# Moving the prompt's compression, half of the first keys and the cache copies between the stages of a hybrid decoder step

## Chip, core and metric

The kernel is one program on one core of a Trainium2 chip. The metric is the time of one execution on the device in microseconds, as the median of several runs. A difference of about 0.2% is what this measurement can tell from none.

## What is computed

One inference step of a two-layer decoder trunk in float32, for a prompt of 256 tokens and for 8 sequences of a sample with 8 new tokens each, over a past of 2048 tokens (320 columns of activations in all, T). Model width 2048, head size 128.

```python
def even_layer(x, ...):
    z = rms_norm(x, norm_g) @ w_in
    q, k, v, ga, glu, gb = split_cols(z, ...)
    o_a = dilated_attention(q, kv_full, ...)            # 3 groups of 8 heads: windows 128, 512, 2048, steps 1, 4, 16
    o_b, new_conv = conv_module(glu, conv_hist, ...)
    mix = concatenate([o_a * silu(ga), o_b * silu(gb)])
    return x + mix @ w_out, new_hists, new_conv

def compress(x, pos, w1, b1, w2):                       # blocks of 32 rows at a stride of 16
    blocks = concatenate([ch[:, :-1], ch[:, 1:]], axis=2) + pos[None, None, :, None, :]
    h = silu(einsum('bnlgd,lde->bnge', blocks, w1) + b1)
    return einsum('bnge,ed->bngd', h, w2)

def odd_layer(x, ...):
    z = rms_norm(x, norm_g) @ w_in
    o = nsa_attention(...)                              # compressed, selected and sliding branches, 16 heads
    return x + (o * silu(gp)) @ w_out, rows, win
```

A last rms_norm follows. Besides the activations, the new window buffers of the dilated attention are outputs (out_a_s: per sequence the old rows moved up by 8, and 8 new rows at the end), and so are the last rows of the prompt (out_a_p), the new rows of the sparse attention and its window.

## The kernel before

The program has five stages, one after the other (PHASES). At the end of each every engine drains, all meet at a barrier, POOL clears the stage's semaphores (Scope.__exit__, L2797), and the next stage begins. Tiles of one stage live in its scope; tiles placed "at top" in a slot, and lasting tiles and semaphores, outlive it.

1. block_even_in: the even layer's input projection (13 groups of 512 output columns, class Proj) and the convolution module. A group of Proj takes its weights in four quarters of 1024 KB that SP loads (L305); ACT casts each to a high half (w_hi, L399), DVE makes the low half (w_lo, L455), and PE multiplies high and low halves with 320 columns (L337, L343). `wide` is a tile of this stage for the convolution's last weights.
2. block_attend_a: dilated attention. Per sequence SP loads keys (ka0, ka1, and ka2 in two pieces, L1054) and values (va, L1060), 2048 KB a piece but for the first of 512 KB; PE turns the keys (L1179) and multiplies them with queries and weights with values. A piece of the next sequence's keys is issued once PE has turned those under it. Prompt heads run beside this. Before the last store of ot, SP loads four quarters of the next stage's first weights early (load_early, L1398, tile w_even_next).
3. block_even_out_odd_in: output projection of the even layer (Proj `out`, 4 groups, residual xT), then input projection of the odd one (Proj `proj`, 11 groups). The input of `out` is mix times gate, each in four parts (class Mix, L1413 to L1425). SP ends with the 16 raw pages of the first sequence and the gates. POOL sends the squares, the load of the compression's weights, and one piece of the cache copies behind each quarter (`send`).
4. block_attend_c: sparse attention. Ahead come the compression's position products (L1506, L1509: 64 products of one column, whose parts are summed by L1516) and the prompt's 64 taps (L2023, 30 columns each), beside eight groups of turns of the first sequence's raw pages (L2429). Then `body(-1)` compresses the first sequence (L2439), and the prompt's second products stand in it (L2030, L2032). A loop over the 8 sequences follows, and at its end the prompt's 16 heads (prompt.heads), with one piece of the cache copies per head on POOL (L1980) and behind these 54 transfers of rows (L1986 for out_a_p, L1988 for the last 8 rows of out_a_s).
5. block_final: output projection of the odd layer and the last norm.

The copies of the old cache rows (DRAM to DRAM) are cut into 176 pieces of about 1 MB, and a table says how many each of the four stages 1, 3, 4 and 5 sends:

```python
PIECES = [88, 60, 12, 16]
```

What PE does at stage 4's start:

```python
                for i in range(2):
                    cmp.pos_products(pe, ob, i)
                for j in range(NRK):
                    prompt.taps(pe, j // 4, j % 4 * 8, 8)
                    turn_raw(0, j)
                body(-1, attend=False)
```

## Time and profile before

| what | value |
| --- | --- |
| time, median of 3 runs (range) | 2502.92 us (2501.77 to 2503.25) |
| the profiled execution: time, span | 2496.51 us, 2494.9 us |
| its mean granted clock | 0.951 |
| busy: PE, DVE, ACT, POOL | 91%, 51%, 29%, 14% of the span |
| transfers | 686.18 MB, mean 275 GB/s |
| first instruction of stages 2, 3, 4, 5 | 858.22, 1205.72, 1683.35, 2347.79 us |

The profiled execution stands 6.4 us below the median. Times in the rows are microseconds from the span's start, means of one instruction nanoseconds. The granted clock is the share of full speed of TensorE: 1.00 is 2.4 GHz and 0.50 is 1.2 GHz. The share of DMA is the mean busy share of the core's 16 DMA engines. An instruction with fp32 data on PE is recorded in two passes, so 8 products are 16 records. PEld is PE's load of weights, SPq the issue of transfers by SyncE. In a timeline the brackets at a row's end give how long the engine stood idle before it, and what ended that.

### The profile page before, as it was taken

To read this page: it belongs to the slowest core of one execution; us is meant where nothing else is said; L and a number is where in the kernel's file an instruction comes from. 1 tells how busy PE (TensorE), PEld (TensorE's weight loads), DVE (VectorE), ACT (ScalarE), POOL (GpSimd) and SP (SyncE) were. 2 spreads that over 40 slices of the span, in tenths; PEclk is the share of its full clock that TensorE was granted. 3 is DMA by queue.
4 is the path that set the end of the run, shared out by engine and by line. 5 is a ranking of instruction groups with operands and counts; after the bars stand their busy time and mean duration, and the time that the engine had idled before them with its cause. 6 is when DMAs were issued, how large, how long until landed. Compare 5 with 4: busy or idle time off the path is not lost. (4 is left out here: it accounts for less than half of the span.)

```text
span 2494.9 us, 49279 instructions
## 1 busy us (share of the span) xinstructions
PE 2273.5 (91%) x18768; PEld 2084.3 (84%) x18768; DVE 1277.1 (51%) x2341; ACT 731.7 (29%) x1061; POOL 343.9 (14%) x570
## 2 busy tenths in 40 slices
PE   8999999999999579988699999969999999967497
PEld 7999999999899557867699999968888888756397
DVE  4337799976457334433355438621333344457343
ACT  5222222223123123322233233211333333234233
POOL 1001100000000122221054010003000000001322
PEclk9999999999999779989799999987999999989698
DMA  8887898888589699999978999884556555545695
GB/s 279 310 297 277 278 312 313 308 301 298 205 314 349 198 390 367 394 398 377 331 288 287 320 349 366 307 296 110 192 194 194 180 168 169 204 137 178 231 345 188
DMA packets 248066, 686.18 MB, mean 275 GB/s; under 512 B 34009, under 2 KB 67329, under 8 KB 244847
## 3 DMA queue, kind: packets, MB, share of 16 engines
q1 hardware_dynamic: 196560, 398.77, 47.0%
q0 software_dynamic: 25920, 251.03, 27.6%
q10 hardware_dynamic: 25472, 34.81, 3.8%
q8 instruction: 78, 1.28, 0.2%
q14 instruction: 36, 0.29, 0.0%
HBM read 631.32 MB, written 250.80 MB: 354 GB/s over the span
## 5 line engine op out<-in xcount | busy, mean ns | idle before, releaser
L337 PE MATMUL zb<-xh,w_hi 128*128 128x320 f32 x1664 | 494.8, 310 | 5.5 <-ACT w_hi L399 3.0
L337 PE MATMUL zb<-xl,w_hi 128*128 128x320 f32 x1664 | 492.0, 309 | 0.0
L399 ACT CAST w_hi<-w 128x2048 fp32r<-128x2048 f32 x103 | 196.4, 1910 | 485.1 <-PE zb L337 259.1
L337 PEld LDWEIGHTS zb<-xh,w_hi 128*128 128x128 f32 x1664 | 314.6, 189 | 8.1 <-issue 5.4
L337 PEld LDWEIGHTS zb<-xl,w_hi 128*128 128x128 f32 x1664 | 313.4, 188 | 0.2
L455 DVE TENSOR_TENSOR w_lo<-w,w_hi 128x2048 fp32r<-128x2048 f32 x104 | 238.4, 2294 | 55.4 <-ACT w_hi L399 53.9
L343 PE MATMUL zb<-xh,w_lo 128*128 128x320 f32 x1664 | 260.9, 308 | 0.0
L2439 PE MATMUL spc<-xtc,cmp_w 128*128 128x254 f32 x1024 | 252.3, 383 | 0.7 <-ACT xtc L2369 0.7
L343 PEld LDWEIGHTS zb<-xh,w_lo 128*128 128x128 f32 x1664 | 248.3, 187 | 0.2 <-DVE w_lo L455 0.2
L337 PE MATMUL zc<-xh,w_hi 128*128 128x320 f32 x704 | 208.3, 311 | 1.5 <-DVE xT L464 1.4
L337 PE MATMUL zc<-xl,w_hi 128*128 128x320 f32 x704 | 207.6, 310 | 0.0
L2439 PEld LDWEIGHTS spc<-xtc,cmp_w 128*128 128x128 f32 x1024 | 182.3, 191 | 22.4 <-issue 4.2
L399 ACT CAST w_hi<-w_even_next 128x2048 fp32r<-128x2048 f32 x58 | 110.5, 1906 | 238.7 <-PE zc L337 101.4
L455 DVE TENSOR_TENSOR w_lo<-w_even_next,w_hi 128x2048 fp32r<-128x2048 f32 x60 | 143.0, 2388 | 45.9 <-ACT w_hi L399 45.7
L1179 PE MATMUL kps<-ident,ka 128*128 128x128 f32 x832 | 122.4, 294 | 35.3 <-DMA ka<-in_cache_a_kv 34.4
L2369 ACT COPY xtc<-spc 128x512 f32<-128x512 f32 x128 | 74.9, 585 | 255.3 <-PE spc L2429 255.3
L1179 PEld LDWEIGHTS kps<-ident,ka 128*128 128x128 f32 x832 | 97.2, 149 | 57.1 <-issue 46.0
L1150 DVE COPY ktt<-kps 128x512 f32<-128x512 f32 x104 | 71.9, 692 | 124.1 <-PE kps L1179 124.1
L337 PEld LDWEIGHTS zc<-xh,w_hi 128*128 128x128 f32 x704 | 132.6, 188 | 2.1 <-issue 2.0
L337 PEld LDWEIGHTS zc<-xl,w_hi 128*128 128x128 f32 x704 | 132.6, 188 | 0.1
L624 POOL DMA_DIRECT2D out<-in_cache_a_kv x88 | 43.1, 490 | 603.7 <-PE zb L337 603.7
L469 DVE TENSOR_TENSOR z<-zb,rx 128x320 f32<-128x320 f32 x104 | 50.2, 497 | 141.5 <-PE zb L343 136.1
(443 smaller groups left out, 3722.9 us busy)
## 6 DMA issues: line engine op xcount, KB each, us to landing
out<-in_cache_a_kv POOLq DMA_DIRECT2D x144, 960.0 KB, 6.5
w<-in_w_in_even SPq DMA_DIRECT2D x104, 1024.0 KB, 8.1
ka<-in_cache_a_kv SPq DMA_DIRECT2D x24, 2048.0 KB, 23.2
va<-in_cache_a_kv SPq DMA_DIRECT2D x24, 2048.0 KB, 25.6
w_even_next<-in_w_in_odd SPq DMA_DIRECT2D x44, 1024.0 KB, 8.0
raw<-in_cache_c_kv SPq DMA_DIRECT2D x128, 256.0 KB, 4.2
sel<-in_cache_c_kv SPq DMA_DIRECT2D x128, 256.0 KB, 5.9
out<-in_cache_a_kv POOLq DMA_DIRECT2D x32, 1008.0 KB, 5.2
```

Of the source, the lines that this page charges most:

```text
L337: ins = pe.matmul(self.banks[c][:, 0:T], self.hi[:, q % 2, j, c * P:(c + 1) * P], x[:, q * self.kq + j, :], start=(q == 0 and j == 0 and m ...
L343: ins = pe.matmul(self.banks[c][:, 0:T], self.lo[:, q, j, c * P:(c + 1) * P], self.xh[:, q * self.kq + j, :], start=False, stop=(q == self ...
L399: act.copy(self.hi[:, q % 2, :, :], self.wt[:, q % 4, :, :]).then_inc(self.hi_ready, 1)
L455: dve.tensor_tensor(self.lo[:, q, :, :], self.wt[:, q, :, :], self.hi[:, q % 2, :, :], ALU.subtract).then_inc(self.lo_ready, 1)
L469: dve.tensor_tensor(self.z[:, c, :], self.banks[c][:, 0:T], self.scale, ALU.mult).then_inc(self.z_ready, 1)
L624: pool.dma_start(*pieces[sent + n]).then_inc(copied, 16)
L1150: copy(ktt[:, q % 4, :], kps[q % 2][:, :]).then_inc(sem, 1)
L1179: ins = pe.transpose(kps[q % 2][:, j * P:(j + 1) * P], kt[g][:, r, h * HD:(h + 1) * HD], k.ident[:, :])
L2369: act.copy(xt[:, 2 * kv:2 * kv + 2, :, chunks:chunks + 2 * n].rearrange("p g l (u n) -> p u (g l) n", n=n), xr[:, :].rearrange("p (u c n) ...
L2439: ins = pe.matmul(hb[i][:, 0:CG * NCS], cmp.w1[:, i, l, :], xt[:, 2 * i:2 * i + 2, l % CS, l // CS:l // CS + NCS], start=(l == 0), stop=(l ...
```

## The change

- Half of the first sequence's keys (the two pieces of ka2) is loaded by SP at the end of stage 1, once `wide` is no longer read; ka2 lies where `wide` lay. Stage 2's first load of keys issues the other two pieces only.
- The early load of the next stage's weights in stage 2 goes (the place at the top is taken), and Proj `out` loads its first group itself.
- The prompt's compression (position products, taps, hidden layer, second products) moves from stage 4's start and body(-1) to stage 3's end, into class Compress; its tiles take the place of the gate weights' halves.
- Stage 3 sends no pieces in its last two groups. In stage 4 the rows of out_a_s and two pieces go out with each of the sequences 1 to 7 (POOL's loop is unrolled for it), the rest behind the loop, and the prompt's heads have six pieces beside them and no rows behind them.

The core of the diff:

```diff
-PIECES = [88, 60, 12, 16]
+PIECES = [88, 52, 20, 16]
...
-        wide = k.sb("wide", [P, KB * WB])
+        wide = k.at_top(0, "wide", [P, KB * WB])
+        k.ka2 = k.at_top(0, "ka2", [P, NQ, NH * HD])
+        k.ka2_in = [k.lasting_sem(f"ka2_in{i}") for i in range(2)]
...
                 proj.sync(sp, lambda q: load_x(q) if q else None)
+                sp.wait_ge(o_ready, KB)
+                for i in range(2):
+                    sp.dma_start(k.ka2[:, 4 * i:4 * i + 4, :], tile_src(k, 2, 4 * i, 4 * i + 4, 0, 0)).then_inc(k.ka2_in[i], 16)
...
-        k.w_even_next = k.at_top(0, "w_even_next", [P, 4, KT // 4, GW]), [k.lasting_sem(f"w_even_in{q}") for q in range(4)]
-        kt = [k.sb("ka0", [P, 1, NH * HD]), k.sb("ka1", [P, 4, NH * HD]), k.sb("ka2", [P, NQ, NH * HD])]
+        kt = [k.sb("ka0", [P, 1, NH * HD]), k.sb("ka1", [P, 4, NH * HD]), k.ka2]
...
-        k_in = [k.sem(f"ka_in{i}") for i in range(4)]
+        k_in = [k.sem(f"ka_in{i}") for i in range(2)] + k.ka2_in
...
-                    for n, (g, lo, hi) in enumerate(pieces):
+                    for n, (g, lo, hi) in enumerate(pieces[:2] if first else pieces):
...
-                load_early(sp, k.w_out_even, *k.w_even_next)
...
+    def taps(self, pe, i):
+        pe.wait_ge(self.xp_ready, 4)
+        for l in range(CB):
+            ins = pe.matmul(self.hidden[i][:, 0:CG * NCP], self.w1[:, i, l, :],
+                            self.xp[:, 2 * i:2 * i + 2, l % CS, l // CS:l // CS + NCP], start=(l == 0), stop=(l == CB - 1))
+        ins.then_inc(self.h_done, 1)
...
+                sp.wait_ge(gl_done, 1)
+                sp.wait_ge(proj.z_stored, 16 * 10)
+                cmp.tokens(sp)
...
-                    for q in range(4):
-                        send(proj, g, q)
+                    if g < proj.n_groups - 2:
+                        for q in range(4):
+                            send(proj, g, q)
...
+                pool.wait_ge(gl_done, 1)
+                pool.memset(zero[:, :], 0.0).then_inc(cmp.zeroed, 1)
...
+                pe.wait_ge(cmp.small, 64)
+                pe.wait_ge(cmp.loaded, 64)
+                for i in range(2):
+                    cmp.pos_products(pe, nbank, i)
+                cmp.taps(pe, 0)
+                cmp.sum_parts(pe, nbank)
+                cmp.taps(pe, 1)
+                cmp.second_products(pe)
...
+                cmp.permute(dve)
+                cmp.dve(dve, nbank)
+                for i in range(2):
+                    cmp.hidden_layer(dve, i)
+                cmp.keep(dve)
```

In stage 4:

```diff
-                with pool.Fori(1, NB) as b:
+                def old_rows(b):
+                    for g, (w, _) in enumerate(GROUPS):
+                        for kv in range(2):
+                            c = kv * QKV + g * NH * HD
+                            pool.dma_start(k.out_a_s[g][b, w - NQ:w, kv, :, :].rearrange("t h d -> t (h d)"),
+                                           k.kv[NP + b * NQ:NP + (b + 1) * NQ, c:c + NH * HD]).then_inc(old_out, 16)
+
+                pieces = stage_pieces(k, 2)
+                for b in range(1, NB):
                     fill_q(b)
                     rows_of(b)
+                    old_rows(b)
+                    for piece in pieces[2 * b - 2:2 * b]:
+                        pool.dma_start(*piece).then_inc(copied, 16)
                 prompt.queries(pool)
                 rows_of(0)
+                old_rows(0)
+                for g, (w, _) in enumerate(GROUPS):
+                    keep = min(w, NP)
+                    for kv in range(2):
+                        c = kv * QKV + g * NH * HD
+                        pool.dma_start(k.out_a_p[g][:, kv, :, :].rearrange("t h d -> t (h d)"), k.kv[NP - keep:NP, c:c + NH * HD]).then_inc(old_out, 16)
                 for dst, c0, c1 in ((k.out_rows_p, 0, 4 * CKV), (k.out_win_p, 4 * CKV, 6 * CKV)):
                     pool.dma_start(dst.rearrange("t c g d -> t (c g d)"), k.kv2[0:NP, c0:c1]).then_inc(rows_out, 16)
                 pool.dma_start(k.out_rows_s.rearrange("b t c g d -> (b t) (c g d)"), k.kv2[NP:T, 0:4 * CKV]).then_inc(rows_out, 16)
-                prompt.rows(pool)
+                prompt.rows(pool, pieces[2 * NB - 2:], copied)
                 pool.wait_ge(rows_out, 16 * (2 * NB + 3))
+                pool.wait_ge(old_out, 16 * 2 * NG * (NB + 1))
+                pool.wait_ge(copied, 16 * PIECES[2])
...
                         if n in TURNS_AT:
                             turn(b, TURNS_AT[n])
 
-                for i in range(2):
-                    cmp.pos_products(pe, ob, i)
                 for j in range(NRK):
-                    prompt.taps(pe, j // 4, j % 4 * 8, 8)
                     turn_raw(0, j)
                 body(-1, attend=False)
                 pe.wait_ge(small_in, 128)
```

PE at stage 3's end and stage 4's start. Names: rc and ob are banks, cmp_w and xpp weights and tokens of the prompt's compression, raw a page. Before:

```order
L373 MATMUL rc<-ident,z 128x128 x8
L373 MATMUL rc<-ident,z 64x128 x4
L1565 UNCONDITIONAL_BRANCH
L2420 UNCONDITIONAL_BRANCH
L1506 MATMUL ob<-cmp_zero 128x256
L1509 MATMUL ob<-cmp_w,cmp_pos 1x128 x64
L2023 MATMUL spc<-xpp,cmp_w 128x30 x8
L2429 MATMUL spc<-ident,raw 128x128 x4
L2023 MATMUL spc<-xpp,cmp_w 128x30 x8
```

And now:

```order
L373 MATMUL rc<-ident,z 128x128 x8
L373 MATMUL rc<-ident,z 64x128 x4
L1556 MATMUL nc<-cmp_zero 128x256
L1559 MATMUL nc<-cmp_w,cmp_pos 1x128 x64
L1523 MATMUL zc<-xpp,cmp_w 128x30 x32
L1566 MATMUL nc<-ones,cmp_parts 128x1 x2
L1523 MATMUL zc<-xpp,cmp_w 128x30 x32
L1542 MATMUL zc<-hhp,cmp_w 128x30
L1544 MATMUL zc<-cmp_w,hhp 15x128 x2
L1620 UNCONDITIONAL_BRANCH
L2443 UNCONDITIONAL_BRANCH
L2452 MATMUL spc<-ident,raw 128x128 x32
```

The branches mark the stage's end. The prompt's compression stands ahead of it, and the eight groups of raw turns stand together behind it.

SP from stage 2's last loads to stage 3's first (va: values, mt and gate: the stages' exchange in DRAM). Before:

```order
L1060 DMA va<-in_cache_a_kv 128x1024
L1060 DMA va<-in_cache_a_kv 128x4x1024 x3
L1065 DMA vnew<-kv 8x1024 x3
L1398 DMA w_even_next<-in_w_out_even 128x4x512 x4
L1077 DMA mt<-ot_sa 128x8x64
L1038 UNCONDITIONAL_BRANCH
L1566 UNCONDITIONAL_BRANCH
L1568 DMA gcol<-in_norm_odd 128x16
L1413 DMA mix<-mt 128x4x320
L1413 DMA gate<-gate 128x4x320
L1413 DMA mix<-mt 128x4x320
```

And now:

```order
L1066 DMA va<-in_cache_a_kv 128x1024
L1066 DMA va<-in_cache_a_kv 128x4x1024 x3
L1071 DMA vnew<-kv 8x1024 x3
L1082 DMA mt<-ot_sa 128x8x64
L1044 UNCONDITIONAL_BRANCH
L1621 UNCONDITIONAL_BRANCH
L1623 DMA gcol<-in_norm_odd 128x16
L1418 DMA mix<-mt 128x4x320
L1418 DMA gate<-gate 128x4x320
L305 DMA w_9351<-in_w_out_even 128x4x512
L1418 DMA mix<-mt 128x4x320
L1418 DMA gate<-gate 128x4x320
```

The four quarters ahead of the last store are gone, and each pair of mix and gate has a quarter of weights behind it. Ahead of this, SP's last two transfers of stage 1 are the pieces of ka2, and its first keys in stage 2 are two transfers.

POOL from the end of stage 4's loop over the sequences (kv, z: the exchange in DRAM; in_cache_a_kv is the source of the pieces). Before:

```order
L1975 DMA qpa_c<-z 128x8x256 x2
L2331 DMA out<-in_cache_c_win 16x16128
L2333 DMA out<-kv 8x512
L2342 DMA out<-kv 256x1024
L2342 DMA out<-kv 256x512
L2343 DMA out<-kv 64x1024
L1980 DMA out<-in_cache_a_kv 16x16128 x12
L1986 DMA out<-kv 128x1024
L1988 DMA out<-kv 8x1024 x8
```

And now, from the last sequence's rows on:

```order
L2348 DMA out<-kv 8x1024 x6
L2357 DMA out<-in_cache_a_kv 16x16128 x2
L2044 DMA qpa_c<-z 128x8x256 x2
L2339 DMA out<-in_cache_c_win 16x16128
L2341 DMA out<-kv 8x512
L2348 DMA out<-kv 8x1024 x6
L2365 DMA out<-kv 128x1024 x2
L2365 DMA out<-kv 256x1024 x4
L2367 DMA out<-kv 256x1024
L2367 DMA out<-kv 256x512
L2368 DMA out<-kv 64x1024
L2049 DMA out<-in_cache_a_kv 16x16128 x6
```

The rows of out_a_s stand with their sequence (6 transfers) together with two pieces; behind the loop only the six rows of the prompt are left, and six pieces.

## Rows read from the trace of the kernel before

**Rows 1.** The page, busy time of each engine.

```profile
PE 2273.5 (91%) x18768; PEld 2084.3 (84%) x18768; DVE 1277.1 (51%) x2341; ACT 731.7 (29%) x1061; POOL 343.9 (14%) x570
```

**Rows 2.** Windows at stage 1's end: stretch, length, engines busy, granted clock, DMA share, GB/s.

```profile
811.00:820.00 9.00, 9.00 (x67) 8.99 (x65) 8.66 (x8) 5.37 (x5) 0.49 (x1) 1.00 0.88 300
820.00:845.00 25.00, 21.78 (x151) 21.25 (x149) 13.95 (x14) 3.45 (x4) 2.40 (x4) 1.00 0.52 171
```

**Rows 3.** PE's waits in stage 2: us in total, times, longest.

```profile
PE kps L1179 <- DMA ka<-in_cache_a_kv: 34.4, 7, 6.7
...
PE ops L1231 <- DMA va<-in_cache_a_kv: 8.7, 4, 3.6
```

**Rows 4.** Window in the middle of stage 2, columns as in rows 2.

```profile
990.00:1150.00 160.00, 145.61 (x2604) 120.11 (x2603) 65.92 (x167) 46.22 (x91) 37.67 (x65) 0.95 1.03 394
```

**Rows 5.** Timeline of SP, stage 2's end: start, length, line, instruction, count.

```profile
1169.52 5.61 SPq L1060 DMA_DIRECT2D va<-in_cache_a_kv  x4
...
1177.38 13.17 SPq L1398 DMA_DIRECT2D w_even_next<-in_w_out_even  x4
1198.39 0.38 SPq L1077 DMA_DIRECT2D mt<-ot_sa  x1
1205.72 0.34 SPq L1568 DMA_DIRECT2D gcol<-in_norm_odd  x1
```

**Rows 6.** Timeline of PE, stage 3's end and stage 4's start.

```profile
1661.59 1.53 PE L373 MATMUL rc<-ident,z 128*128 128x128 f32 x12 [0.58 <-DVE z L469]
1683.71 1.22 PE L1506 MATMUL ob<-cmp_zero 128*128 128x256 f32 x2 [20.58 <-POOL cmp_zero L2307]
1684.86 6.14 PE L1509 MATMUL ob<-cmp_w,cmp_pos 128*1 128x128 f32 x128
1690.93 1.97 PE L2023 MATMUL spc<-xpp,cmp_w 128*128 128x30 f32 x16
1692.74 0.63 PE L2429 MATMUL spc<-ident,raw 128*128 128x128 f32 x4
...
1698.26 3.46 PE L2023 MATMUL spc<-xpp,cmp_w 128*128 128x30 f32 x16
...
1719.94 2.06 PE L2439 MATMUL spc<-xtc,cmp_w 128*128 128x254 f32 x4 [0.67 <-ACT xtc L2369]
...
1725.52 0.50 PE L1516 MATMUL ob<-ones,cmp_parts 128*128 128x1 f32 x4
```

**Rows 7.** Windows in stage 4, columns as in rows 2.

```profile
1697.00:1724.00 27.00, 26.33 (x119) 25.21 (x119) 0.00 (x0) 4.09 (x7) 6.42 (x13) 0.50 0.10 24
1760.00:2160.00 400.00, 398.09 (x3088) 323.99 (x3086) 157.04 (x362) 123.85 (x257) 15.70 (x42) 1.00 0.57 184
```

**Rows 8.** Timeline of SP, stage 4's end, start of stage 5.

```profile
2302.80 27.25 SPq L1969 DMA_DIRECT2D mt<-qpa_c  x6
2347.79 0.36 SPq L1767 DMA_DIRECT2D gcol<-in_final_norm  x1
```

**Rows 9.** Timeline of DVE in stage 3's first 45 us.

```profile
1212.02 1.49 DVE L1418 TENSOR_TENSOR mix<-mix,gate 128x1280 f32<-128x1280 f32 x1 [13.65 <-DMA gate<-gate]
...
1245.88 2.25 DVE L464 TENSOR_TENSOR xT<-xT,zc 128x320 f32<-128x320 f32 x4 [7.83 <-PE zc L343]
```

**Rows 10.** Timeline of PE, first instruction of stage 3.

```profile
1216.63 0.60 PE L337 MATMUL zc<-gate_lo,w_hi 128*128 128x320 f32 x1 [18.75 <-DVE mix_lo L1420]
```

**Rows 11.** The page's costliest groups, ACT's copy of turned raw rows.

```profile
L2369 ACT COPY xtc<-spc 128x512 f32<-128x512 f32 x128 | 74.9, 585 | 255.3 <-PE spc L2429 255.3
```

**Rows 12.** Timeline of POOL, from the sixth piece to stage 4's end.

```profile
2258.43 0.49 POOL L1980 DMA_DIRECT2D out<-in_cache_a_kv  x1 [6.70 <-PE ob L2061]
...
2300.98 0.52 POOL L1986 DMA_DIRECT2D out<-kv  x1
...
2324.28 3.99 POOL L1988 DMA_DIRECT2D out<-kv  x8
```

More of the change, by code:

```diff
@@ new lines, in hidden_exp, with hidden_layer @@
+    def hidden_exp(self, act, i):
+        act.wait_ge(self.h_done, i + 1)
+        wait(act, self.hh_ready, i)
+        act.activation(self.he[:, :], self.hidden[i][:, 0:CG * NCP], ACT.Exp, bias=self.nbias[:, i:i + 1], scale=-1.0).then_inc(self.h_exp, 1)
+    def hidden_layer(self, dve, i):
+        link = Chain(dve, self.h_chain, 2 * i)
+        dve.wait_ge(self.h_exp, i + 1)
+        link(dve.tensor_scalar(self.he[:, :], self.he[:, :], 1.0, None, ALU.add))
+        link(dve.reciprocal(self.he[:, :], self.he[:, :]))
+        dve.scalar_tensor_tensor(self.hh[:, i, :], self.hidden[i][:, 0:CG * NCP], self.bias[:, i:i + 1], self.he[:, :],
+                                 ALU.add, ALU.mult).then_inc(self.hh_ready, 1)
@@ new lines, in second_products, with keep @@
+    def second_products(self, pe):
+        pe.wait_ge(self.hh_ready, 2)
+        pe.matmul(self.second_k[:, 0:CG * NCP], self.w2[:, 0, :], self.hh[:, 0, :], start=True, stop=True)
+        for g in range(CG):
+            ins = pe.matmul(self.second_v[0:NCP, g * HD:(g + 1) * HD], self.hh[:, 1, g * NCP:(g + 1) * NCP], self.w2[:, 1, :], start=True, stop=True)
+        ins.then_inc(self.w2_done, 1)
+    def keep(self, dve):
+        dve.wait_ge(self.w2_done, 1)
+        dve.tensor_copy(self.prompt_k[:, :], self.second_k[:, 0:CG * NCP]).then_inc(self.kept, 1)
+        dve.tensor_copy(self.prompt_v[:, :], self.second_v[0:NCP, :]).then_inc(self.kept, 1)
@@ L1559, in block_even_out_odd_in @@
         x = Scaled(k, "2", xT, gcol, nbank)
-        out = Proj(k, "2", k.w_out_even, mixed.hi, mixed.lo, banks, [(4, 0, 0, None)], residual=xT, slot=0, early=k.w_even_next)
+        out = Proj(k, "2", k.w_out_even, mixed.hi, mixed.lo, banks, [(4, 0, 0, None)], residual=xT, slot=0)
         GP0, GP, Q0, Q, R0, R = range(6)
@@ L1899 @@
 NSC = O_C + NCS
-Prompt = namedtuple("Prompt", "tokens loads tables stores queries rows hidden_exp act taps second heads compressed permute hidden_dve keep dve")
+Prompt = namedtuple("Prompt", "loads tables stores queries rows act heads dve")
 def prompt_c(k, cmp, tiles, sps, tps, ops, raw_free, banks_free):
-    q_all, xk, kk, v, tab, q, xp, sc, cmask, gr, hh, he, kc, vc, pt, pc, st = tiles
+    q_all, kk, v, tab, q, sc, cmask, gr, kc, vc, pt, pc, st = tiles
     ot = q_all
-    hidden = (sps[1][:, 512:1024], tps[0])
-    second_k, second_v = tps[1][:, 0:P], tps[1][:, P:P + CKV]
-    xp_ready, in_, kv_in, gates_in, rows_out = k.sem("pc_xp_ready"), k.sem("pc_in"), k.sem("pc_kv_in"), k.sem("pc_gates_in"), k.sem("rows_a_out")
-    h_done, h_exp, hh_ready, w2_done, kc_ready = (k.sem(n) for n in ("hp_done", "hp_exp", "hhp_ready", "w2p_done", "kcp_ready"))
+    kv_in, gates_in = k.sem("pc_kv_in"), k.sem("pc_gates_in")
     loaded = [k.sem(f"pc_loaded{u}") for u in range(CG)]
@@ L2017, in act @@
         steps(act, step)
-    def taps(pe, i, lo, n):
-        if i == 0 and lo == 0:
-            pe.wait_ge(xp_ready, 4)
-        for l in range(lo, lo + n):
-            ins = pe.matmul(hidden[i][:, 0:CG * NCP], cmp.w1[:, i, l, :],
-                            xp[:, 2 * i:2 * i + 2, l % CS, l // CS:l // CS + NCP], start=(l == 0), stop=(l == CB - 1))
-        if lo + n == CB:
-            ins.then_inc(h_done, 1)
-    def second(pe):
-        pe.wait_ge(hh_ready, 2)
-        pe.matmul(second_k[:, 0:CG * NCP], cmp.w2[:, 0, :], hh[:, 0, :], start=True, stop=True)
-        for g in range(CG):
-            ins = pe.matmul(second_v[0:NCP, g * HD:(g + 1) * HD], hh[:, 1, g * NCP:(g + 1) * NCP], cmp.w2[:, 1, :], start=True, stop=True)
-        ins.then_inc(w2_done, 1)
     def heads(pe):
@@ L2155, in dve @@
         steps(dve, step)
-    return Prompt(tokens, loads, tables, stores, queries, rows, hidden_exp, act, taps, second, heads, kc_ready, permute, hidden_dve, keep, dve)
+    return Prompt(loads, tables, stores, queries, rows, act, heads, dve)
 def block_attend_c(nc, k):
@@ L2165, in block_attend_c @@
         cmp = k.compress
-        cmp.start()
         raw = k.raw
@@ L2572, in body @@
                                 turn_raw(b + 2, n // 2 - NRK)
-                            if not attend and n == 2:
-                                cmp.sum_parts(pe, ob)
                             if n == 26:
                                 second_k(b + 1)
-                            if not attend and n == 28:
-                                prompt.second(pe)
                         if not attend:
```

103 lines of the change are left out of this document (35 added, 68 removed).

## The prediction

> **What bounds the kernel now.** I read the page's busy times first: TensorE (PE) is busy 2273.5 us of the span [rows 1], so no edit gains anything unless it takes work off PE or closes one of the stretches in which PE stands. The slices and the waits put those stretches in stage 2, which waits for its keys, and at the four boundaries between stages. So I went on to the windows of each of these places, to PE's waits in stage 2, and to the timelines of PE, SyncE (SP), VectorE (DVE) and GpSimd (POOL) at each boundary.
>
> Stage 1's last 34 us leave transfer time free. The DMA engines carry 300 GB/s from 811 to 820 us and 171 GB/s from 820 to 845, with PE at full clock on weights that are already in the core [rows 2]. Stage 2 is the opposite: PE waits 34.4 us for keys and 8.7 us for values [rows 3], while the DMA engines are full, share 1.03 at 394 GB/s [rows 4]. Whatever is carried less there comes off the time, up to those 43 us. At its end SP issues the last values, then four pieces of the next stage's weights, then the store of the result, and stage 3's first instruction follows 7.3 us behind that store [rows 5]. At 1663 us PE has done the last turns of stage 3, and works again at 1683.7 [rows 6]. Stage 4's loop over sequences is PE bound: 398.09 of 400 us busy, DMA share 0.57 [rows 7]. At stage 4's end 17.7 us pass from SP's last store (issued by 2330.05) to the next stage's first instruction [rows 8].
>
> **The change, part by part.** Gains have a minus. Profiled execution before: 2496.5 us, 6.4 below the median of the runs, 2502.9.
>
> *1. Half of the first keys in stage 1.* Two transfers of 2048 KB, 4.19 MB, are issued once the buffer under them is free, behind SP's last weights at about 811. Free capacity from there to 845 is about 394 less 300 GB/s for 9 us and 394 less 171 for 25 us, 6.4 MB [rows 2, 4], so they fit. What they can disturb is the last stores of stage 1. Below: 0. Above: half a megabyte still ahead of these stores, and its share in them, 3 us. I take +0.5, nearest to what the free capacity says.
>
> *2. Stage 2 carries 4.19 MB less.* Its first sequence issues two key transfers, not four, so values and every later load come earlier. At 394 GB/s this is 10.6 us [rows 4]. It is worth that only while PE has waits left to give: 43.1 us of them [rows 3], so all of it. The early weights (w_even_next, another 4.19 MB, issued from 1177.4) leave too. They ride beside the last values (issued 1169.5 to 1175.1) and beside the last store; I put the values 2.5 us and the store 1 us earlier. Sum -14.1. Ends: -8 (the later sequences keep part of their waits because POOL's own loads pace them) and -17 (the tail gives half of the early weights' own 10.6). By the Trainium skill, "DMA: Bandwidth & Descriptors", section "Bandwidth", loads from HBM are bound by about 358 GB/s of a core, which would price the first 4.19 MB at 11.7 us; the trace disagrees, with 394.
>
> *3. Stage 3 starts without weights in the core.* In before, eight loads of mix and gate, 5.24 MB, follow the stage's first instruction of 1205.7 [rows 5], DVE multiplies the first pair at 1212.0 [rows 9] and PE starts at 1216.6 [rows 10]. Now 9.43 MB are issued in turn, each weight quarter behind its pair. The first quarter has 1.31 MB ahead of it, so 2.36 MB at 394 GB/s are 6.0 us, and with the 5.9 us that the first pair needed from its issue, some of it latency, it is in at 1214.5 at the soonest; ACT's cast and the chain of products then give a PE start near 1219, +2.5. The residual xT, added by DVE at 1245.9 [rows 9], and group 1's weights land later; +1 for those. Sum +3.5. Ends: 0 (all hidden) and +10.6 (the 4.19 MB in front of everything).
>
> *4. The prompt's compression closes stage 3.* See the order of PE above. PE goes on at 1663.1. Position products: 1.22 + 6.14 us at half clock [rows 6], so 3.7 at full, to 1666.8. The taps are 64 products of 30 columns. Eight of them took 1.97 us at full clock and 3.46 at half [rows 6], so each half (32) costs 7.9 or 13.8 us. Which clock? Before, it fell some 6 us after the taps began and stayed at 0.50 from 1697 to 1724, though PE was busy 26.33 of 27 us [rows 7]: what ran were just these taps and small turns. So: 5.6 us of the first half at full clock, the other 3.8 at half, to 1676.2; then 13.8, to 1690.0 with the sum of the parts (0.50 us [rows 6]) between, 1690.5. The chain of exp, reciprocal, product, second products and copies is six short steps, some 3 us: 1693.5. All stores of stage 3, and what else made PE stand 20.58 us between the stages [rows 6], end under this. Stage 4's PE then starts about 2 us on, 1695.5. It does the eight groups of raw turns (0.63 each [rows 6], but each goes on over ACT's copy of 0.585 [rows 11] and two hand-overs about as long again, an estimate of 1.78), 14.2 us, and is at the loop of products at 1709.7 where it was at 1719.94 [rows 6]: -10.2. Inside that loop the sum of parts and the second products are gone, -1.0. Sum -11.2. Ends: half clock from the first tap +4, so -7; full clock throughout -9.5, so -20.7.
>
> *5. Old rows and pieces in the sample's loop.* POOL sends per sequence six transfers of 32 KB and two pieces of about 1 MB more, DRAM to DRAM, eight issues at about half a microsecond each, as those of before [rows 12]; no wait stands in front of them, so the fill of the next queries is not held. The share of the DMA engines rises from 0.57 [rows 7] by some 0.1 to 0.2, not to full. PE is 1.9 us in 400 short of busy. I take +0.8, ends 0 and +5.
>
> *6. Stage 4's end.* Before, POOL sends 54 transfers of rows from 2300.98 to 2328.3 [rows 12], SP's last store is issued by 2330.05, and stage 5 begins at 2347.8, 17.7 us later [rows 8]. Nothing is moved in its last 12 us [rows 7], so the stores had landed by 2336 and something else held the barrier. At stage 2's end, where POOL had sent nothing large for a while, the whole way from the store's issue took 7.3 us [rows 5]. The difference that I see is POOL's 54 sends right ahead of the end: I read the 12 us as POOL finishing what it had written for them. Now POOL's last send is the sixth piece, which before went at 2258.4 [rows 12], over 70 us ahead of the end. With 7 us behind 2330.05 stage 5 starts at 2337: -10.8. Ends: -4 (only the rows' traffic leaves the stores) and -12.5. Stages 1 and 5 keep their own ends.
>
> *7. Eight pieces leave stage 3's last two groups*, where PE is not waiting: 0.
>
> Sum: 0.5 - 14.1 + 3.5 - 11.2 + 0.8 - 10.8 = -31.3, so a profiled execution of about 2465 and a median of 2502.9 - 31.3 = 2471.6.
>
> **Rivals.**
> (a) *The clock stays up in the taps.* PE comes to them from full projections, not from 20 us of rest, and the raw turns are no longer between them. Then 9.5 us more go: 2462. Against it: the fall at 1697 came 13 us after PE had begun to work and while it did not rest [rows 6, 7]. The Trainium skill, "TensorE: Matmul & The Clock Gate", section "Part 1: The HAM clock gate", says that an idle array is throttled and activity releases it, which would give this case; the trace disagrees, with 0.50 at 26.33 of 27 us busy.
> (b) *Stage 2's gain is given back at stage 3's start.* If the quarters share the bandwidth evenly with all mix and gate loads, and xT's landing then closes group 0, the full 10.6 us return, 7 more than in the sum, and if the later sequences keep their pace only 8 are won: -31.3 + 7 + 6 = -18: 2485. For it: 9.43 MB at 394 GB/s are 24 us. Against it: PE needs the last quarter only some 21 us after its start.
> (c) *The quiet behind stage 4 is not POOL's.* It could be SP's stores (the last issued by 2330.05) or the barrier's own. Then term 6 is -1 to -4, and the time about 2480. For it: no row shows POOL at work in those 12 us. Against it: stage 2's end has the same kind of store and barrier, and took 7.3.
> (d) *Slower: the sample's loop begins to wait for its pages.* A piece goes in front of a page's or a selected block's load. With term 5 at 0 the rest gains 32; to be slower by over 5 us the loop must lose 37 us, 5.3 us in each of the seven sequences. That is the case if both pieces of a sequence delay loads that PE stands for. Each piece moves about 1 MB in and out, so at 394 GB/s some 5 us, and two are 10 us per sequence: with no slack the loop loses 70, and the time is 2540; it decides from half of that. Against it: PE waited for no DMA there, and raw pages are loaded a sequence ahead.
>
> **How the numbers follow.** My sum as it stands has 0.5, (a) 0.13, (b) 0.15, (c) 0.13, (d) 0.04; 0.05 for a loss elsewhere that eats the gain down to nothing. The predicted time is the first case's, 2471.6. The range takes in (a), (b) and (c), each within its ends: 2458 to 2487. About 0.2% (5 us) is what a measurement of this kernel can tell from no change: faster by more 0.92, within 0.04, slower by more 0.04.
>
> **What would show it.** Stage 2's first instruction at 858 to 859; two key transfers in stage 1's trace; stage 2 from 347 us to about 333, with PE's key waits down by about 11; PE's first product in stage 3 some 13.5 us behind the stage's start, not 10.9; stage 3 running to 1693 on the old clock of before, with the taps' records at 3.46 us per eight in their second half; PE's busy share in the sample's loop still over 0.99; 7 us, not 17.7, from SP's last store in stage 4 to stage 5. The prediction is wrong if the DMA engines' relief in stage 2 shows up as the same PE waits on another load, or if the end of stage 4 stays at 17 us.

## The result and the profile after

| | before | changed |
| --- | --- | --- |
| median of 10 runs | 2500.84 us | 2493.06 us |
| lowest to highest | 2495.74 to 2503.25 | 2483.84 to 2496.44 |
| the profiled execution: time, span | 2496.51, 2494.9 | 2488.14, 2486.5 |

The ratio is 0.9967 (95% interval 0.9955 to 0.9979): faster by 0.33%, 8 us, where 31 were forecast. So the question is where 23 us went. The two spans, cut at the same places of the program (all from the timelines of SP and PE; "b7" is PE's turn of the last sequence but one's result, which stands at the start of sequence 7's attention):

| stretch | before | changed | difference | forecast |
| --- | --- | --- | --- | --- |
| stage 1 | 858.2 | 858.3 | 0 | +0.5 |
| stage 2 | 347.5 | 336.0 | -11.5 | -14.1 |
| stage 3's start to its last turns | 455.9 | 462.3 | +6.4 | +3.5 |
| last turns to first compression product of the sequences | 58.4 | 48.3 | -10.1 | -10.2 |
| from there to b7 | 444.6 | 442.5 | -2.1 | -0.2 |
| b7 to the prompt's first head | 40.7 | 59.6 | +19.0 | 0 |
| first head to SP's last store issued | 124.8 | 127.4 | +2.6 | 0 |
| from there to stage 5 | 17.7 | 3.5 | -14.3 | -10.8 |
| stage 5 | 147.1 | 148.6 | +1.5 | 0 |

The differences sum to -8.5, the spans' difference of -8.4 but for rounding. Each figure is of one profiled execution. How far such a figure moves from one execution to the next can be seen on stage 1, whose code is the same here and in e4 below: 858.3 and 855.9 us. One stretch stands out: the last sequence, 19.0 us longer. PE's waits in stage 4 of the changed kernel name what it waits for (us in total, times, longest):

```profile
PE spc L2085 <- DVE qpc L2128: 23.8, 15, 3.3
PE xsb L2504 <- DMA sel<-in_cache_c_kv: 15.4, 4, 4.3
```

In the kernel before no wait for sel, the blocks that the selection picks, is among them; the wait for qpc there is 24.5 us, the same. All four waits lie in the last sequence. What is sent there is in POOL's timeline (start, length, line, instruction, count):

```profile
2118.70 0.48 POOL L2331 COPY qc<-qsc 128x64 f32<-128x64 f32 x2 [52.96 <-PE spc L2521]
...
2120.18 3.01 POOL L2348 DMA_DIRECT2D out<-kv  x6
2123.18 1.02 POOL L2357 DMA_DIRECT2D out<-in_cache_a_kv  x2
...
2127.05 3.00 POOL L2348 DMA_DIRECT2D out<-kv  x6
2130.04 3.23 POOL L2365 DMA_DIRECT2D out<-kv  x6
2133.26 1.10 POOL L2367 DMA_DIRECT2D out<-kv  x2
2134.36 0.51 POOL L2368 DMA_DIRECT2D out<-kv  x1
```

SP issues the last sequence's blocks from 2133.35, right behind it. Issuing 15 loads of the sequence ahead of it took 10.23 us, and the 16 of this one 22.82. In the kernel before the 16 of the last sequence took 12.31, and the slowest load of a selected block landed 11.8 us after its issue, against 24.0 in the changed kernel. The changed kernel's two lines, then that of before:

```profile
2080.17 10.23 SPq L2288 DMA_DIRECT2D sel<-in_cache_c_kv  x15
...
2133.35 22.82 SPq L2288 DMA_DIRECT2D sel<-in_cache_c_kv  x16
```
```profile
2150.50 12.31 SPq L2278 DMA_DIRECT2D sel<-in_cache_c_kv  x16
```

Read with the windows (columns as in rows 2): while the blocks are awaited, PE is busy 36.01 of 60 us, and its clock falls to 0.63, so the work between the waits runs slowly too. The kernel before has 0.85 in its last 40 us of the same sequence.

```profile
2110.00:2150.00 40.00, 39.27 (x305) 31.50 (x303) 15.50 (x39) 9.63 (x21) 16.16 (x32) 1.00 0.73 263
2150.00:2210.00 60.00, 36.01 (x239) 26.52 (x240) 19.98 (x54) 8.12 (x19) 0.00 (x0) 0.63 0.51 173
```
```profile
2167.00:2207.00 40.00, 26.62 (x237) 19.48 (x237) 19.35 (x50) 8.11 (x19) 0.00 (x0) 0.85 0.22 67
```

The other rows that answer to those of before. Stage 2's waits [rows 3] and its end [rows 5]: the waits for keys fell by 5.4 us only and those for values by 0.5; the last store is issued at 1188.94, and stage 3 begins 5.3 us behind it, where it was 7.3:

```profile
PE kps L1184 <- DMA ka<-in_cache_a_kv: 29.0, 5, 7.8
...
PE ops L1236 <- DMA va<-in_cache_a_kv: 8.2, 5, 3.4
```
```profile
1188.94 0.41 SPq L1082 DMA_DIRECT2D mt<-ot_sa  x1
1194.23 0.35 SPq L1623 DMA_DIRECT2D gcol<-in_norm_odd  x1
```

The whole of stage 2 in one window, before and changed. PE is busy 3.2 us less for the same instructions, at a mean granted clock of 0.91 where it was 0.89:

```profile
858.22:1205.72 347.50, 286.14 (x5034) 234.51 (x5034) 126.32 (x315) 86.57 (x168) 74.36 (x132) 0.89 1.00 374
```
```profile
858.26:1194.23 335.97, 282.90 (x5034) 232.50 (x5034) 126.31 (x315) 86.75 (x168) 74.73 (x132) 0.91 0.97 361
```

PE's first product of stage 3 [rows 10] and DVE's addition of xT [rows 9]: 14.7 us behind the stage's start where it was 10.9, and 44.1 where it was 40.2:

```profile
1208.90 0.60 PE L337 MATMUL zc<-gate_lo,w_hi 128*128 128x320 f32 x1 [20.47 <-DVE mix_lo L1425]
```
```profile
1238.33 2.25 DVE L464 TENSOR_TENSOR xT<-xT,zc 128x320 f32<-128x320 f32 x4 [0.95 <-PE zc L343]
```

PE at the end of stage 3 and the start of stage 4 [rows 6]. The first 32 taps took 9.15 us, the second 13.84, at the half clock; then the turns, 1.79 us apart. The window below the timeline lies within the second 32:

```profile
1656.54 1.53 PE L373 MATMUL rc<-ident,z 128*128 128x128 f32 x12 [0.58 <-DVE z L469]
...
1658.43 3.67 PE L1559 MATMUL nc<-cmp_w,cmp_pos 128*1 128x128 f32 x128
1662.04 9.15 PE L1523 MATMUL zc<-xpp,cmp_w 128*128 128x30 f32 x64
...
1671.86 13.84 PE L1523 MATMUL zc<-xpp,cmp_w 128*128 128x30 f32 x64
1686.95 0.63 PE L1542 MATMUL zc<-hhp,cmp_w 128*128 128x30 f32 x2 [1.25 <-DVE hhp L1537]
...
1690.55 1.08 PE L2452 MATMUL spc<-ident,raw 128*128 128x128 f32 x4 [2.01 <-PEq L2810]
1692.31 1.12 PE L2452 MATMUL spc<-ident,raw 128*128 128x128 f32 x4 [0.68 <-ACT xtc L2396]
...
1704.84 2.06 PE L2462 MATMUL spc<-xtc,cmp_w 128*128 128x254 f32 x4 [0.68 <-ACT xtc L2396]
```
```profile
1672.00:1685.00 13.00, 13.00 (x62) 13.00 (x62) 1.10 (x5) 0.29 (x1) 0.00 (x0) 0.50 0.01 1
```

And SP at stage 4's end [rows 8]: 3.5 us from the last store (issued by 2334.40) to stage 5.

```profile
2307.37 27.03 SPq L2038 DMA_DIRECT2D mt<-qpa_c  x6
2337.87 0.36 SPq L1844 DMA_DIRECT2D gcol<-in_final_norm  x1
```

The prediction says that nothing is moved in the last 12 us of stage 4 before and names rows 7, which do not reach so far. This window of the kernel before shows it, with 0 GB/s:

```profile
2336.00:2348.00 12.00, 0.00 (x0) 0.00 (x0) 0.00 (x0) 0.19 (x1) 0.00 (x0) 0.50 0.00 0
```

### The profile page after: what moved, and what is told of

It reads as the page before. It is cut to its first block and busy times, and to the rows that moved or that the text cites. A ratio compares the mean times of both kernels' runs of the same rounds, so it can differ in the third digit from the quotient of the medians.

```text
span 2486.5 us, 49193 instructions
## 1 busy us (share of the span) xinstructions
PE 2285.7 (92%) x18768; PEld 2092.9 (84%) x18768; DVE 1275.6 (51%) x2341; ACT 732.8 (29%) x1061; POOL 340.0 (14%) x570
## 5 line engine op out<-in xcount | busy, mean ns | idle before, releaser
L399 ACT CAST w_hi<-w 128x2048 fp32r<-128x2048 f32 x161 | 306.9, 1908 | 732.5 <-PE zb L337 254.6
L455 DVE TENSOR_TENSOR w_lo<-w,w_hi 128x2048 fp32r<-128x2048 f32 x164 | 379.3, 2315 | 115.2 <-ACT w_hi L399 106.8
L343 PE MATMUL zc<-xh,w_lo 128*128 128x320 f32 x704 | 112.4, 313 | 3.3 <-DVE w_lo L455 3.3
L1155 ACT COPY ktt<-kps 128x512 f32<-128x512 f32 x104 | 61.0, 587 | 169.8 <-PE kps L1184 169.8
```

Source lines behind the costliest of these rows:

```text
L343: ins = pe.matmul(self.banks[c][:, 0:T], self.lo[:, q, j, c * P:(c + 1) * P], self.xh[:, q * self.kq + j, :], start=False, stop=(q == self ...
L399: act.copy(self.hi[:, q % 2, :, :], self.wt[:, q % 4, :, :]).then_inc(self.hi_ready, 1)
L455: dve.tensor_tensor(self.lo[:, q, :, :], self.wt[:, q, :, :], self.hi[:, q % 2, :, :], ALU.subtract).then_inc(self.lo_ready, 1)
L1155: copy(ktt[:, q % 4, :], kps[q % 2][:, :]).then_inc(sem, 1)
```

## The experiments

Each kernel is the changed one with the edit shown, unless it says otherwise. Ratios are to the kernel before. For all of them the changed kernel's own ratio, 0.9967, is the one to compare with.

### Who holds the last sequence's blocks

**e1: the prompt's six row copies spread over the sequences.**

```diff
                     for piece in pieces[2 * b - 2:2 * b]:
                         pool.dma_start(*piece).then_inc(copied, 16)
+                    if b < 7:
+                        prompt_rows(b - 1)
```

(prompt_rows(n) sends one of the six; their loop behind the sequences is gone.)

> The changed kernel, but the prompt's six row copies (5.2 MB read and written) go out one with each of the sequences 1 to 6, not all six behind the loop. Theory (the burst): they stand in front of the last sequence's selected blocks. Then PE's 15.4 us of waits for sel fall to 2 or less, the first prompt head starts 15 to 19 us earlier than in the changed kernel, and the time is 0.6 to 0.8% under the changed kernel's (about 0.989 to 0.991 of the kernel before). Rival (the two pieces and the old rows of sequence 7 do it): at least 10 us of the waits stay and the time moves by less than 5 us (0.995 to 0.997). Second rival (more traffic in the loop makes each sequence wait): the waits spread over sequences 1 to 6, time about the changed kernel's.

Measured: 0.9906 (0.9891 to 0.9921), 2476.99 us. The waits for sel are 3.4 us in 2, b7 to the first head 44.9 us where the changed kernel has 59.6, the time from there on as before. The burst is the cause; more traffic within the sequences costs nothing (442.9 us up to b7 against 442.5). Issuing the last sequence's 16 loads still takes 19.82 us, so the long issue is not what costs; PE's waits are.

```profile
PE xsb L2506 <- DMA sel<-in_cache_c_kv: 3.4, 2, 2.8
```

**e2: the two pieces of sequence 7 beside the heads, the burst kept.**

```diff
-                    for piece in pieces[2 * b - 2:2 * b]:
+                    for piece in pieces[2 * b - 2:2 * b] if b < 7 else []:
...
-                prompt.rows(pool, pieces[2 * NB - 2:], copied)
+                prompt.rows(pool, pieces[2 * NB - 4:], copied)
```

> The changed kernel, but the two pieces of sequence 7 are sent beside the prompt's heads; the burst of rows behind the loop stays. Theory (the burst): the two pieces are 2.1 of about 9.5 MB that are sent there, so PE's waits for sel fall from 15.4 to some 10 to 13 us and the time by 3 to 5 us (ratio to before 0.9945 to 0.996). Rival (the pieces do it): waits 2 or less, time 15 us under the changed kernel's (0.990).

Measured: 0.9944 (0.9928 to 0.9960), waits for sel 9.5 us, b7 to the first head 55.7 us. So it is not one kind of transfer: the two pieces (2.1 MB) are worth 4 us of this stretch, the six rows (5.2 MB) 15.

### What made stage 4's end long

**e3: all 54 row copies behind the sixth piece.**

```diff
                 prompt.rows(pool, pieces[2 * NB - 2:], copied)
+                for g, (w, _) in enumerate(GROUPS):
...
+                for b in range(NB):
+                    old_rows(b)
```

> The changed kernel, but all 54 row copies go out at stage 4's end, behind the last piece, as in the kernel before. Theory on the end (POOL's quiet time belongs to the transfers that it has sent shortly before): the stretch from SP's last store's issue to stage 5's first instruction grows from 3.5 us back to 14 to 18. Theory on the burst: PE's waits for sel fall to 2 or less, so the last sequence gains 15 to 19 us. Together the time is within 5 us of the changed kernel's (ratio to before 0.995 to 0.999). Rival on the end (the quiet time hung on something else, the twelve pieces beside the heads): the stretch stays under 8 us and the time falls by 10 to 15 us (0.991).

Measured: 0.9904 (0.9891 to 0.9917), and 3.5 us behind the last store. That looks like the rival, but POOL's timeline shows that the experiment did not do what it was to do: with six pieces fewer beside the heads the copies began at 2255.6 and were sent by 2283.1, over 40 us ahead of the end. It is one more kernel without the burst (waits for sel 2.6 us), and shows only that the 54 sends cost nothing when they are done so early.

**e5: the same, but POOL waits for the head of the kernel before first.**

```diff
             pool.dma_start(*piece).then_inc(copied, 16)
+        pool.wait_ge(pv_done, 14)
```

> As the run with all 54 row copies behind the sixth piece, but POOL waits for the head beside which the twelfth piece went before, and sends them only then, so they run up to stage 4's end as in the kernel before. Theory (the quiet time goes with sends right ahead of the end): the stretch from SP's last store's issue to stage 5's first instruction is 14 to 18 us, not 3.5, and the time is 10 to 14 us over the run with the rows behind the sixth piece (ratio to before 0.994 to 0.996). Rival (it hung on something else of the kernel before): the stretch stays under 6 us, ratio 0.990 to 0.991. PE's waits for sel stay at 3 us or less in both.

**e6: only the six large ones there.**

> As the changed kernel, but only the prompt's six large row copies (5.2 MB) are sent right ahead of stage 4's end; the 48 small ones stay with their sequences. If the quiet time goes with the number of sends, the stretch behind SP's last store is under 7 us and the time near the run with spread rows (ratio 0.990 to 0.9925). If it goes with their bytes, it is 10 us or more (ratio 0.994 to 0.996). PE's waits for sel fall to 3 us or less, as the burst is gone.

Measured: e5 0.9938 (0.9922 to 0.9955), e6 0.9900 (0.9882 to 0.9918). By the medians e5 is 7 us over e3 (2486.67 and 2479.59 us), less than the 10 to 14 expected; e6 came out as expected, but for waits for sel of 4.5 us. SP at stage 4's end, first e5, then e6:

```profile
2297.28 26.85 SPq L2038 DMA_DIRECT2D mt<-qpa_c  x6
2341.61 0.36 SPq L1844 DMA_DIRECT2D gcol<-in_final_norm  x1
```
```profile
2299.02 26.74 SPq L2038 DMA_DIRECT2D mt<-qpa_c  x6
2329.44 0.36 SPq L1844 DMA_DIRECT2D gcol<-in_final_norm  x1
```

The stretch is 17.5 us with 54 sends of 6.8 MB from 2297.26 to 2324.7, 3.7 us with 6 sends of 5.2 MB from 2296.74 to 2300.9. So it is not the bytes by themselves. Whether it is the number of small sends or how late they end, the traces settle. Each engine's last instruction of a stage is a DRAIN, ahead of the barrier; POOL's comes once POOL has seen its own transfers land. Below are POOL's and SP's at stage 4's end in the kernel before, e5, e6, e3 and the changed kernel, in this order (duration in ns three times, then the start in us twice):

```profile
L2252 POOLq DRAIN  x1: 10272/10272/10272, 2336.0 to 2336.0; - x1
L2252 SPq DRAIN  x1: 7/7/7, 2336.4 to 2336.4; - x1
```
```profile
L2263 POOLq DRAIN  x1: 8069/8069/8069, 2332.2 to 2332.2; - x1
L2263 SPq DRAIN  x1: 7/7/7, 2332.4 to 2332.4; - x1
```
```profile
L2263 POOLq DRAIN  x1: 8069/8069/8069, 2320.1 to 2320.1; - x1
L2263 SPq DRAIN  x1: 7/7/7, 2327.9 to 2327.9; - x1
```
```profile
L2262 POOLq DRAIN  x1: 8069/8069/8069, 2292.3 to 2292.3; - x1
L2262 SPq DRAIN  x1: 7/7/7, 2328.4 to 2328.4; - x1
```
```profile
L2262 POOLq DRAIN  x1: 8069/8069/8069, 2268.3 to 2268.3; - x1
L2262 SPq DRAIN  x1: 7/7/7, 2336.6 to 2336.6; - x1
```

POOL's DRAIN takes 8.07 us in the four kernels with the change, whether 54 sends, six large ones or none of the rows stand ahead of it. What differs is its start. In e5 and in the kernel before it starts when SP's stores have only just landed, and nearly all of it stands in the way. In e3 it is over 28 us ahead of SP's, in the changed kernel 60. In e6 it ends at 2328.2, when SP's has just come at 2327.9: the six large copies cost nothing there by a narrow margin. So the end of the stage goes with how late POOL's last transfer lands, not with the number of sends. Why POOL's DRAIN takes as long as it does, and 10.27 us in the kernel before, is open.

### What the keys and the early weights are worth

**e4: both.** ka2's keys come in stage 1, and the early weights are back in the same place, once the last keys are turned.

```diff
                 load_v(NB - 1)
+                sp.wait_ge(turned, NB * NQUAD)
+                load_early(sp, k.w_out_even, *k.w_even_next)
```

> The changed kernel, but the early load of the output projection's first weights is back in stage 2's tail, into the place of ka2 once its last keys are turned. Theory: stage 3's first product comes 10.9 us behind the stage's start again, not 14.4, and its output projection's first group ends some 4 us sooner; stage 2 gets longer by 1 to 3 us, since the weights ride beside the last values. Time 2 to 5 us under the changed kernel's (ratio to before 0.9945 to 0.996). Rival (the tail of stage 2 loses as much as stage 3 gains): within 1 us of the changed kernel's. The burst's waits stay at 15 us.

**e7: neither; keys and weights as in the kernel before, the rest of the change kept.**

> The changed kernel with its keys and first weights as before: all four first key transfers in stage 2, the output projection's first weights early. The moved compression and the moved copies stay. Theory: stage 2 is back at 346 to 349 us (336.0 in the changed kernel), stage 3's first product at 10.9 us behind its start; the time is 3 to 7 us over the changed kernel's (ratio 0.998 to 1.0), since the keys' 11.5 us in stage 2 had cost 5 to 6.5 us in stage 3. Rival (the keys were worth nothing, the stage only got a better clock): stage 2 within 3 us of 336.

Measured: e4 0.9936 (0.9923 to 0.9948), e7 0.9986 (0.9969 to 1.0003).

| | stage 2 | first product of stage 3 | to the last turns | stage 2 and this |
| --- | --- | --- | --- | --- |
| e7 (keys in 2, weights early) | 348.4 | 11.4 | 455.2 | 803.6 |
| changed (keys in 1, no early weights) | 336.0 | 14.7 | 462.3 | 798.3 |
| e4 (keys in 1, weights early) | 336.6 | 11.3 | 456.2 | 792.8 |

The keys are worth 11.8 us (348.4 less 336.6). Without the early weights stage 2 wins 0.6 more, and stage 3 loses 6.1. This loss is the low end of what the traces show: in e1, e2, e3, e5 and e6, whose stage 3 is the changed kernel's, the way to the last turns takes 464.8 to 468.2 us, and with early weights (e4, e7, e10) 455.2 to 457.2, so it is 5 to 13 us. By the medians e4 is 8 us under the changed kernel, more than the 2 to 5 expected.

### What the compression's move is worth

**e8: the compression back at stage 4's start**, with all else as changed (the code of the kernel before for it).

> The changed kernel with the prompt's compression back at stage 4's start. Theory: the stretch from the last turns of stage 3 to stage 4's start is 22 us again (34.0 in the changed kernel) and the first product of the sequences' compression comes 36 us behind the stage's start (14.3), in all 10 us more, so the time is 8 to 12 us over the changed kernel's (ratio 1.000 to 1.002). Rival (the move is worth less, since stage 3 gets its stores later): under 5 us more.

Measured: 0.9935 (0.9918 to 0.9951), 2484.81 us: not 10 us slower than the changed kernel but faster. My theory falls. PE in e8:

```profile
1654.86 1.53 PE L373 MATMUL rc<-ident,z 128*128 128x128 f32 x12 [0.58 <-DVE z L469]
1666.51 1.22 PE L1511 MATMUL ob<-cmp_zero 128*128 128x256 f32 x2 [10.13 <-POOL cmp_zero L2301]
...
1699.59 2.06 PE L2452 MATMUL spc<-xtc,cmp_w 128*128 128x254 f32 x4 [0.68 <-ACT xtc L2382]
```

From the last turns to the first compression product it is 44.7 us, against 48.3 in the changed kernel and 58.4 before. PE's idle stretch ahead of stage 4 is 10.13 us, where it was 20.58 [rows 6]. So the 10 us at this boundary did not need the compression to cover them: they are gone without it. Something else in the change shortened stage 3's end, and what is left there to test is the removal of the last eight pieces.

**e11: e8 with the eight pieces back in stage 3's last two groups. e12: the same, with the gate's store ahead of them.**

```diff
                 for g in range(proj.n_groups):
-                    if g < proj.n_groups - 2:
-                        for q in range(4):
-                            send(proj, g, q)
+                    for q in range(4):
+                        send(proj, g, q)
```

e12 has beside this, ahead of the sends:

```diff
+                    if g == proj.n_groups - 2:
+                        pool.wait_ge(gate_ready, KT)
+                        pool.dma_start(k.gate.rearrange("(k p) t -> p k t", p=P), mix[:, :, :]).then_inc(gate_stored, 16)
```

> The kernel with the compression back in stage 4, and now the eight pieces too back in stage 3's last two groups (so 12 in stage 4, one per sequence 1 to 6 and six beside the heads). Theory (the eight pieces, with the gate's store behind them, made stage 3's end last): from the last turns to stage 4's first transfer 20 to 23 us as in the kernel before, not 11.6, and the time 8 to 11 us over that run. Rival (the short end came with something else, such as the rows that left the end of stage 4): it stays at 11 to 13 us.

> As the run with the eight pieces back in stage 3's last groups, but the gate's store (2.6 MB) is issued ahead of them, not behind. If the place of the store is what counts, the end of stage 3 is at 12 to 15 us and the time within 4 us of the run without the pieces. If the eight pieces' own traffic and sends count, it stays at 18 to 22 us.

Measured: e11 0.9957 (0.9943 to 0.9972), e12 0.9915 (0.9896 to 0.9933), so e11 is 6 us over e8, a little less than expected, and e12 no slower than e8. e11 and e12 differ in the place of the store alone: 9 us by the medians (2490.99 and 2482.16), with intervals that do not meet. From the last turns to stage 4's first transfer: e8 11.6 us, e12 15.2, e11 22.8, before 22.1. In program order POOL's pieces stand ahead of the gate's store of 2.6 MB, and each waits for a quarter of the projection. POOL in e11, e8 and e12:

```profile
1652.79 0.49 POOL L1641 DMA_DIRECT2D out<-in_cache_a_kv  x1 [6.55 <-PE zc L337]
1653.77 1.22 POOL L1665 DMA_DIRECT2D gate<-mix  x1 [0.49 <-issue]
```
```profile
1593.29 0.49 POOL L1641 DMA_DIRECT2D out<-in_cache_a_kv  x1 [6.55 <-PE zc L337]
1594.27 1.22 POOL L1666 DMA_DIRECT2D gate<-mix  x1 [0.49 <-issue]
```
```profile
1594.58 1.22 POOL L1657 DMA_DIRECT2D gate<-mix  x1 [0.49 <-issue]
```

With the pieces the store leaves at 1653.77, where the stage has little left to do; without them, or ahead of them, at 1594.3 to 1594.6. Of the 11.2 us of this stretch the store's place is worth 7.6 (22.8 less 15.2) and the pieces themselves 3.6, which the times do not show (e12 sends fewer pieces in stage 4 than e8, and its waits for sel are 11.5 us, not 15.6). POOL's DRAIN is a small part of the 7.6: SP's own, which follows the landing of SP's transfers, comes 20.6 us behind the last turns in e11 and 13.6 in e12. My reading, not tested alone, is that the late store shares the DMA engines with SP's last loads and stores.

### The losses mended together

**e9: compression in stage 4, early weights as in e4, large copies spread** (the six rows with sequences 1 to 6, the three stores of new rows with sequence 2, the pieces of sequence 7 beside the heads). **e10: the same with the compression in stage 3.**

> The changed kernel with three edits: compression back at stage 4's start, early weights back (in ka2's place), and the large copies spread: the prompt's six rows one with each of the sequences 1 to 6, the three stores of new rows with sequence 2, the pieces of sequence 7 beside the heads. Theory (the three losses add up: 5 us at stage 3's start, 15 to 19 in the last sequence, 2 to 4 in the compression's move): about 24 us under the changed kernel's, ratio 0.985 to 0.989; no waits for sel. Rival (the compression's move pays in company of the others): the run beside this with the compression in stage 3 is faster by over 2 us.

> As the run with all three edits, but with the compression at stage 3's end as in the changed kernel. Theory: 2 to 4 us slower than with the compression in stage 4, ratio 0.986 to 0.990, since the stretch from stage 3's last turns to the sequences' first compression product is 48 us against 45. Rival: it is faster, as the stores of stage 3 hide under it.

Measured: e9 0.9841 (0.9826 to 0.9857), 2463.53 us; e10 0.9854 (0.9829 to 0.9880), 2462.01 us. No wait for sel in either; b7 to the first head 42.2 and 39.1 us, where the kernel before has 40.7. That is 30 us under the changed kernel and 38 under the one before. Neither order of the compression wins: the intervals overlap, and from the last turns to the first product it is 48.4 us in e9, where taps ran at half clock for longer than in e8, and 49.5 in e10. Both sides of that expectation missed; where the compression stands is worth nothing that these runs can tell. So the 8 us that e8 won over the changed kernel are not put down to it.

## Why the prediction was wrong

**Stage 1, right.** The keys went into free transfer time: stage 2 begins at 858.3, not 858.2.

**Stage 2, near in its sum and half right in its mechanism.** Forecast -14.1, measured -11.5. The keys' 10.6 us measured 11.8 (e7 against e4), so the bytes were priced about right. At the 358 GB/s of the Trainium skill ("DMA: Bandwidth & Descriptors", section "Bandwidth") the estimate is 11.7 us, which this difference cannot tell from 10.6; the changed kernel's own window from 990 to 1130 us shows 393 GB/s. But the prediction wanted the gain to come out of PE's waits, with those for keys down by about 11, and they fell by 5.4, those for values by 0.5. Of the rest, 3.2 us are PE's busy time at a higher granted clock (0.91 for 0.89) and 2.0 the way from the last store to stage 3. The other step that failed is the tail: the early weights' leaving was priced at -3.5 and gave -0.6. My reading, which no run tests, is that they ride in time that the last values do not need.

**Stage 3's start, sized too small.** Forecast +3.5, measured +6.4, and e4 takes back 6.1. PE starts 3.8 us later, not 2.5, and at xT it is still 3.9; the other 2.5 come behind it, where the next weights were given a share of 1. Rival (b) had this mechanism with 10.6; the profiled executions put the loss at 5 to 13, on both sides of it.

**The boundary, right in its sum and wrong in its reason.** 48.1 us were forecast from the last turns to the sequences' first product, 48.3 measured; position products, taps, the clock's fall within the first half and the turns' 1.79 us came as worked out, and rival (a) did not occur: the clock fell to 0.50 under the taps. But the gain of 10 was put down to the compression covering stage 3's stores, and the eight pieces that leave stage 3 were costed at 0 because PE was not waiting for them. Without the compression's move the boundary is no longer: 3.6 us shorter in e8, 1.1 in e9 against e10. With the pieces put back it is nearly as long as before (55.9 us in e11, 58.4 before). That the sum came out was luck: one cause stood in for another of the same size. The failed step is number 7: what had to be asked was not who waits for the pieces but what is queued behind them on POOL. It was the gate's store.

**The copies in the sample's loop (number 5): the step that made the prediction wrong.** It was +0.8 for a mean load (share 0.57 and 0.1 to 0.2 more). Up to b7 that held, 442.5 us. The cost was in one place, behind the loop, where the change sends with sequence 7 the last old rows, six rows of the prompt and two more pieces on top of what was there: +19.0 us, 15.4 of them waits for sel. Rival (d) named these waits and asked for 5.3 us in each of seven sequences; all of it came in the one sequence that the burst meets. POOL's order, as shown with the change, has all of this in a row; my sum has no term for it, only one for a sequence's share.

**Stage 4's end, right and undersized.** Forecast -10.8, measured -14.3: the whole quiet time goes, and 3.5 us are left, not the 7.3 of stage 2. Rival (c) falls. The quiet is POOL's, as the prediction had it: its DRAIN of 10.27 us stood behind the last transfers, and in the changed kernel it starts 68 us ahead of SP's. The other 4 us are SP's last stores, which had landed 6.3 us after the last issue before and 2.2 in the changed kernel.

Left open: 2.6 us more from the first head to the last store, which moved from 121.5 to 128.2 us over these kernels with no edit that would explain it; 1.5 us more in stage 5, seen with every kernel that has the compression in stage 3 (148.6 to 149.3) and with none that has it in stage 4 (147.0 to 147.4); and what sets the length of POOL's DRAIN.

## What to carry to other kernels

A mean load says nothing of a burst: before moving transfers, list what the issuing engine sends within the few microseconds around each load that another engine stands for, above all at a loop's end, where a peeled last iteration and the code behind the loop fall together. A transfer that nobody waits for still has a price when a store that a barrier waits for is queued behind it on the same engine. And a gain that comes out at the forecast size proves the sum, not the reason; undoing one part alone is what showed here that the part believed to earn 10 us earned nothing that could be measured. At a stage's end, look for each engine's last instruction, and for what lets it start.

## What the runs showed of the hardware

GpSimd's DRAIN at a stage's end took 8.07 us in stage 4 of the changed kernel, e3, e5 and e6, whatever was sent right ahead of it, and 10.27 in the kernel before, with 0 GB/s moved beside it. In the kernel before it starts at 2336.0 us, with the last of GpSimd's transfers landed. It holds the next stage back only where it starts late: 17.5 us from the last store's issue to the next stage in e5, 3.5 to 3.7 where it was over by then.

TensorE fell to the half clock while it did nothing but products of 30 columns without a gap: 13.84 us for 32 of them, where four times the 1.97 us of rows 6, 7.9, is the time at full clock; the window from 1672 to 1685 us has 0.50 with PE busy 13.00 of 13 us. "TensorE: Matmul & The Clock Gate" of the Trainium skill, section "Part 1: The HAM clock gate", ties the full clock to activity; the trace disagrees where the taps run, in the kernel before [rows 7] and in the changed one, since PE is busy throughout in the profile's sense.
